# GpSimd normalises tiles 10 to 17, and the first two blocks' banks are emptied before the next statistics

### What is the reference?

```python
h = layer_norm(x) * ln_in_g + ln_in_b            # 2048 x 1024
hc = layer_norm(ctx) * ln_in_g + ln_in_b         # 256 x 1024
u = h * (1 + scale) + shift                      # adaLN; the context has its own scale and shift
p = u @ w_in                                     # the columns x_m (512 of 2464) first
xc = silu(dwconv_centred(x_m, conv_w, conv_b))   # width 3
q, k, v = headwise(xc, w_mq), headwise(xc, w_mk), headwise(x_m, w_mv)
g = concatenate([q, k, v], -1) @ w_gate + b_gate
...                                              # attention, bidirectional mLSTM, output projection, layer norm
```

### What was edited?

GpSimd takes over pairs 5 to 8 (tiles 10 to 17): it adds the epsilon, raises to the power -0.5, negates the mean, and normalises both tiles. Tiles 6 to 9 stay on VectorE and ScalarE. VectorE and ScalarE empty the banks of block 0 and most of those of block 1 before the statistics of tiles 6 to 9. The transposes of pairs 3 and 4 leave block 1's projection and come after block 0's convolution and values; the gates and keys of block 0 come before block 2's projection. The transposes inside the projections of blocks 2 and 3 come after the second and the fourth group of features, not after the first and the second. ScalarE's and VectorE's loops are written as functions; those not shown hold the same instructions as before.

```diff
+    nm = sbx(sm2, "nm", [128, NT])
+    mhalf = sbx(sm2, "mhalf", [128, 2])
...
         if j >= 1:
             groups += [("c", j - 1, f) for f in range(4)]
             groups += [("v", j - 1, f) for f in range(ntile(j - 1))]
-        if j >= 2:
-            groups.append(("g", j - 2, 0))
-            groups += [("k", j - 2, f) for f in range(ntile(j - 2))]
+        if j == 1 or j >= 3:
+            i = 0 if j == 1 else j - 2
+            groups.append(("g", i, 0))
+            groups += [("k", i, f) for f in range(ntile(i))]
     groups += [("gate", 0, 0), ("g", 4, 0)] + [("k", 4, f) for f in range(4)]
...
             for i in range(6, NT):
-                e.wait_ge(v_xn, i - 5)
+                if i < 16:
+                    e.wait_ge(v_xn, i - 5)
+                else:
+                    e.wait_ge(p_xn, i - 15)
                 load(i)
...
-            e.wait_ge(v_xn, 12)
+            eng.memset(mhalf[:], -0.5).then_inc(p_xrs, 1)
+
+            def normalise(i):
+                mean, rs = stats[:, 2 * i:2 * i + 2, 0], stats[:, 2 * i:2 * i + 2, 1]
+                n = 1 + 3 * (i - 5)
+                e.wait_ge(v_ln, 6 * i + 6)
+                eng.tensor_scalar(out=rs, in0=rs, scalar1=LN_EPS, scalar2=1.0, op0=ALU.add, op1=ALU.mult).then_inc(p_xrs, 1)
+                eng.tensor_scalar(out=nm[:, 2 * i:2 * i + 2], in0=mean, scalar1=-1.0, scalar2=1.0, op0=ALU.mult, op1=ALU.mult).then_inc(p_xrs, 1)
+                e.wait_ge(p_xrs, n + 2)
+                eng.tensor_tensor(out=rs, in0=rs, in1=mhalf[:], op=ALU.pow).then_inc(p_xrs, 1)
+                e.wait_ge(p_xrs, n + 3)
+                e.wait_ge(t_tr, 2 * (i - 2) + 2)
+                for t in range(2):
+                    ti = 2 * i + t
+                    eng.tensor_scalar(out=xn[ti % 4], in0=xt[ti % 6], scalar1=nm[:, ti:ti + 1], scalar2=stats[:, ti, 1:2],
+                                      op0=ALU.add, op1=ALU.mult).then_inc(p_xn, 1)
+
+            normalise(5)
             eng.dma_start(out=WBa[:, :, 0:416], in_=win_v[:, :, 0:416]).then_inc(d_wba, 16)
-            e.wait_ge(v_xn, NT)
+            for i in range(6, 9):
+                normalise(i)
+            e.wait_ge(p_xn, 8)
             for i in range(2):
                 eng.dma_start(out=wadag[i], in_=wada_v[:, 4 * i:4 * i + 4, 2048:3072]).then_inc(d_wada[4 + i], 16)
...
             def transposes(i):
-                e.wait_ge(v_xn, 2 * i + 2)
+                if i < 5:
+                    e.wait_ge(v_xn, 2 * i + 2)
+                else:
+                    e.wait_ge(p_xn, 2 * i - 8)
                 e.wait_ge(a_uT, i - 1)
...
                     m.then_inc(t_ring, 1)
-                    if f < 2 and 1 <= j < 4:
-                        transposes(2 * j + 1 + f)
+                    if f in (1, 3) and 2 <= j < 4:
+                        transposes(2 * j + 1 + f // 2)
...
             m.then_inc(t_ring, 1)
-            for j in range(5):
+            project(0)
+            project(1)
+            conv(0)
+            tokens("v", 0)
+            transposes(3)
+            gates(0)
+            tokens("k", 0)
+            transposes(4)
+            for j in range(2, 5):
                 project(j)
-                if j >= 1:
-                    conv(j - 1)
-                    tokens("v", j - 1)
-                if j >= 2:
+                conv(j - 1)
+                tokens("v", j - 1)
+                if j >= 3:
                     gates(j - 2)
                     tokens("k", j - 2)
             conv(4)
...
             gather(2)
-            for j in range(7):
-                if 1 <= j < 4:
-                    gather(2 * j + 1)
-                    gather(2 * j + 2)
-                if j < 3:
-                    rstd(2 * j + 3, 2 * j + 5, 6 + 2 * j)
+            def x_features(j):
+                t0, N, c0 = xcols(j)
+                for f in (0, 2):
+                    g = gno["x", j, f]
+                    e.wait_ge(t_ring, g + 1)
+                    eng.activation(out=xmT[:, f, c0:c0 + N], in_=RING[g % 4][:, 0:N], func=AF.Copy).then_inc(a_ring, 1)
+                    if j in (2, 3):
+                        gather(2 * j + 1 + f // 2)
+
+            def c_features(j):
+                t0, N, c0 = xcols(j)
+                e.wait_ge(d_vecs, 16)
+                for f in range(4):
...
+                                   bias=vecs[:, V_CB + f:V_CB + f + 1]).then_inc(a_ring, 1)
+
+            x_features(0)
+            x_features(1)
+            rstd(3, 5, 6)
+            c_features(0)
+            v_tokens(0)
+            gather(3)
+            k_tokens(0)
+            gather(4)
+            for j in range(2, 7):
...
+                    x_features(j)
+                if j < 6:
+                    c_features(j - 1)
                     v_tokens(j - 1)
-                if j >= 2:
+                if j >= 3:
                     k_tokens(j - 2)
...
             modulate(0)
             modulate(1)
-            for j in range(7):
-                if j < 3:
-                    statistics(2 * j + 3)
-                    statistics(2 * j + 4)
-                if 1 <= j < 4:
-                    modulate(j + 1)
+            def x_feature(j, f):
+                t0, N, c0 = xcols(j)
+                bk = done("x", j, f)
+                eng.tensor_copy(out=xmT[:, f, c0:c0 + N], in_=bk[:, 0:N]).then_inc(v_ring, 1)
...
+            x_feature(0, 1)
+            x_feature(0, 3)
+            x_feature(1, 1)
+            statistics(3)
+            statistics(4)
+            x_feature(1, 3)
+            normalise(3)
+            normalise(4)
+            v_tokens(0)
+            gate_rows(0)
+            k_tokens(0)
+            statistics(5)
+            modulate(2)
+            statistics(6)
+            for j in range(2, 7):
                 for f in (1, 3):
                     if j < 5:
-                        t0, N, c0 = xcols(j)
-                        bk = done("x", j, f)
-                        eng.tensor_copy(out=xmT[:, f, c0:c0 + N], in_=bk[:, 0:N]).then_inc(v_ring, 1)
+                        x_feature(j, f)
                     if j < 3:
-                        normalise(2 * j + 3 + f // 2)
-                if 1 <= j < 6:
-                    t0, N, c0 = xcols(j - 1)
-                    for f in range(1, ntile(j - 1), 2):
-                        bk = done("v", j - 1, f)
-                        eng.tensor_copy(out=Vtm[:, t0 // 128 + f, :, 0:128], in_=bk.rearrange("p (h n) -> p h n", n=128)).then_inc(v_ring, 1)
+                        statistics(7 + f // 2)
+                if j < 4:
+                    modulate(j + 1)
+                if j < 6:
+                    v_tokens(j - 1)
                 if j == 6:
...
+                if j >= 3:
+                    gate_rows(j - 2)
+                    k_tokens(j - 2)
```

More of the change, by code:

```diff
@@ L182, in build_nc @@
     v_ln, a_rs, v_xn = sem("v_ln"), sem("a_rs"), sem("v_xn")
+    p_xrs, p_xn = sem("p_xrs"), sem("p_xn")
     t_tr, a_uT, v_uT = sem("t_tr"), sem("a_uT"), sem("v_uT")
@@ L417, in _ @@
             gather(2)
-            for j in range(7):
-                if 1 <= j < 4:
-                    gather(2 * j + 1)
-                    gather(2 * j + 2)
-                if j < 3:
-                    rstd(2 * j + 3, 2 * j + 5, 6 + 2 * j)
-                if j < 5:
-                    t0, N, c0 = xcols(j)
[L426 to L429, removed]
-                if 1 <= j < 6:
-                    t0, N, c0 = xcols(j - 1)
[L432 to L437, removed]
+            def x_features(j):
[10 more added lines that the diff above has]
+                for f in range(4):
+                    g = gno["c", j, f]
+                    e.wait_ge(t_ring, g + 1)
+                    eng.activation(out=xcT[:, f, t0:t0 + N], in_=RING[g % 4][:, 0:N], func=AF.Silu,
+                                   bias=vecs[:, V_CB + f:V_CB + f + 1]).then_inc(a_ring, 1)
[8 more added lines that the diff above has]
+            for j in range(2, 7):
+                if j < 5:
+                    x_features(j)
+                if j < 6:
+                    c_features(j - 1)
                     v_tokens(j - 1)
-                if j >= 2:
+                if j >= 3:
                     k_tokens(j - 2)
@@ L527, in _, with v_tokens @@
             modulate(1)
-            for j in range(7):
-                if j < 3:
-                    statistics(2 * j + 3)
-                    statistics(2 * j + 4)
-                if 1 <= j < 4:
-                    modulate(j + 1)
+            def x_feature(j, f):
+                t0, N, c0 = xcols(j)
+                bk = done("x", j, f)
+                eng.tensor_copy(out=xmT[:, f, c0:c0 + N], in_=bk[:, 0:N]).then_inc(v_ring, 1)
+            def v_tokens(j):
+                t0, N, c0 = xcols(j)
+                for f in range(1, ntile(j), 2):
+                    bk = done("v", j, f)
+                    eng.tensor_copy(out=Vtm[:, t0 // 128 + f, :, 0:128], in_=bk.rearrange("p (h n) -> p h n", n=128)).then_inc(v_ring, 1)
```

(11 more changed lines are left out.)

### Where does the old version spend its time?

How to read it: one execution, slowest core, us unless ns; L and a number is a source line. 1 busy time by engine, 2 the same in 40 slices (tenths; PEclk the granted TensorE clock), 3 DMA queues, 4 the chain that set the end, 5 groups by cost and what they waited for, 6 DMA issues and landing times.

```text
span 700.6 us, 12750 instructions; the slowest of 8 cores (692.2 to 700.6 us)
## 1 busy us (share of the span) xinstructions
PE 602.1 (86%) x3735; PEld 292.7 (42%) x3735; DVE 474.9 (68%) x1114; ACT 475.9 (68%) x725; POOL 322.1 (46%) x339
## 2 busy tenths in 40 slices
PE   0443889886778999997799999999999999999994
PEld 0332444643434555553344434443344333334441
DVE  2846944347765647776388768876887666657887
ACT  1200574644646556565699999999999999984554
POOL 5000000043333532123245466666777777746997
PEclk9996899879999999999799999999999999999998
DMA  8997633040009430003890011001100210001333
GB/s 189 183 146 217 163 57 65 3 90 0 1 1 157 28 61 1 2 2 37 96 203 31 0 61 32 32 1 60 31 31 30 61 62 31 0 1 60 123 151 150
DMA packets 32754, 46.47 MB, mean 66 GB/s; under 512 B 9232, under 2 KB 23568, under 8 KB 32496
## 3 DMA queue, kind: packets, MB, share of 16 engines
q1 hardware_dynamic: 16816, 31.52, 15.8%
q0 software_dynamic: 15872, 14.14, 13.9%
HBM read 50.37 MB, written 8.39 MB: 84 GB/s over the span
## 4 chain that ended last, share of the span: by engine, by line
PE 49%; ACT 1%; issue 1%; DVE 1%; DVEq 0%; ACTq 0%
PE pair L1346 19%; PE pair L1362 17%; PE pair L1386 7%; PE pair L1330 2%; ACT PT L1419 1%; PE pair L1384 1%; PE pair L1321 1%; PE pair L1316 1%; PE pair L1311 1%; DVEq L1133 0%; DVE st6o L1563 0%; DVE Q L1487 0%; ACT Vp L1130 0%; ACT Kh L1409 0%; DVE qnT L1548 0%
## 5 line engine op out<-in xcount | busy, mean ns | idle before, releaser
L1419 ACT ACTIVATE PT<-pair 128x1024 bf16<-128x1024 f32 x288 | 277.5, 1021 | 14.9 <-PE pair L1346 12.4
L1362 PE MATMUL pair<-PT,Vp 128*128 128x512 bf16 x576 | 171.4, 379 | 0.3 <-ACT PT L1419 0.3
L1346 PE MATMUL pair<-Q,Kh 128*128 128x512 bf16 x288 | 86.7, 383 | 2.6 <-DVE Q L1487 2.2
L1346 PE MATMUL pair<-Q,Kn 128*128 128x512 bf16 x288 | 85.4, 377 | 0.5 <-ACT PT L1419 0.2
L1362 PEld LDWEIGHTS pair<-PT,Vp 128*128 128x128 bf16 x576 | 55.5, 97 | 69.7 <-issue 2.1
L892 ACT ACTIVATE Cs<-Cst,Et 128x129 bf16<-128x129 f32 x128 | 41.1, 394 | 55.6 <-DVE Cst L973 55.6
L696 POOL TENSOR_TENSOR Vw<-Vtm,wt 128x516 bf16<-128x516 bf16 x36 | 37.6, 1048 | 72.9 <-PE pair L820 72.0
L785 PE MATMUL pair<-uT,WBb 128*128 128x512 bf16 x256 | 61.7, 385 | 0.0
L1386 PE MATMUL pair<-wout,ycatT 128*128 128x512 bf16 x256 | 60.5, 379 | 0.0
L278 PE MATMUL pair<-uT,rope 128*128 128x512 bf16 (+1 forms) x160 | 38.5, 403 | 15.7 <-ACT xmT L429 10.8
L1509 DVE RECIPROCAL rden<-rden 128x512 f32<-128x512 f32 x15 | 50.1, 3343 | 0.0
(11 more groups left out here) (242 smaller groups left out, 1159.2 us busy)
## 6 DMA issues: line engine op xcount, KB each, us to landing
extra<-x SPq DMA_DIRECT2D x8, 512.0 KB, 8.3
ycatT<-w_ada POOLq DMA_DIRECT2D x4, 1024.0 KB, 28.4
out<-rope SPq DMA_DIRECT2D x8, 512.0 KB, 2.8
uT<-x SPq DMA_DIRECT2D x7, 512.0 KB, 4.3
out<-qnT SPq DMA_DIRECT2D x7, 512.0 KB, 2.7
Kh<-x SPq DMA_DIRECT2D x6, 512.0 KB, 12.2
qnT<-x SPq DMA_DIRECT2D x4, 512.0 KB, 4.9
WBb<-w_in POOLq DMA_DIRECT2D x2, 1024.0 KB, 8.6
```

Of the source, the lines that this page charges most:

```text
L1346: m = eng.matmul(SC[g % 2][:, 512 * k:512 * k + 512], lhsT=Kp[hp % 2][a][:, kt * 128:kt * 128 + 128], rhs=Qp[P % 2][a][:], start=True, sto ...
L1362: m = eng.matmul(ACC[a], lhsT=Vp[hp % 2][:, kt, 64 * a:64 * a + 128], rhs=PT[g % 3][:, k, :], start=(kt == 0), stop=(kt == NT - 1))
L1419: eng.activation(out=PT[n % 3][:].rearrange("p k t -> p (k t)"), in_=SC[n % 2][:], func=AF.Exp, scale=ATT_SCALE).then_inc(a_exp, 1)
```

### What were the times without the change?

| | |
|---|---|
| time, median of 3 runs | 700.8 us (698.88, 700.8, 746.96) |
| profiled execution | 702.14 us; span of the slowest core 700.6 us, of all cores 692.2 to 700.6 us |
| busy, share of the span | TensorE 86%, VectorE 68%, ScalarE 68%, GpSimd 46% |
| first stage | about 0 to 139 us |
| 50 to 75 us, busy | TensorE 14.2 us of 25, VectorE 15.5, ScalarE 5.3, GpSimd 0; granted clock 0.73 |
| 75 to 105 us, busy | TensorE 25.6 us of 30, VectorE 21.3, ScalarE 20.1, GpSimd 2.8; granted clock 0.94 |
| 105 to 140 us, busy | TensorE 31.2 us of 35, VectorE 14.2, ScalarE 18.7, GpSimd 0.7; granted clock 0.93 |

### Faster or slower?

Run time stayed within half a per cent, down by 0.46%.

The changed kernel takes 697.56 us (median of 7 runs, 696.79 to 698.0) against 700.83 us for the kernel before: a ratio of 0.9954, with a 95% interval of 0.9943 to 0.9964. That is 3.3 us faster. The profiled execution took 697.93 us; its slowest core has a span of 696.4 us. Executions more than 1.5% longer than the fastest of their kernel, such as the 746.96 us ahead, are left out of all ratios; where their cores are on record, one die shows a lower granted clock.

A forecast was written before the change was run, and what follows sets the result against it. Up to 140 us TensorE was taken to wait for tiles to be loaded, normalised, transposed and modulated. 4.4 us gained at block 2, 6 us in all by block 4, gave 694.7 us against 700.8, between 690 and 700.

The forecast's parts named there:

- The schedule by hand: First stage: block 2's projection starts at 76.7 instead of 81.1, blocks 3 and 4 at about 92.8 and 108; 6 us gained.
- block 2 still hangs on the landing of tiles 6 to 9: Ahead of block 2's modulation: the last of these tiles land at 61.0, so their statistics end at about 64.
- these 6 us: From block 4's start to the kernel's end: nothing behind changes and runs in order, so the 6 us arrive in full.
- about 4 us for a pair with its power: GpSimd's normalisation: two passes of 1.2, a power of at most 1.0, two short steps; about 4 us against 1.5.
- The way to a slower kernel: GpSimd's passes stretch to some 5 us beside VectorE, block 4 starts at 128, time 714 us; slower had chance 0.03.

### Why was the prediction right, and where it was too large?

Forecast were 694.7 us, within 690 to 700, and a change of less than 2%; measured were 697.56 against 700.83, 3.3 us and not 6.

**The main cause of the gain** is two parts that need each other. The new order has the convolution, values, gates and keys of block 0 out of the way when block 2 is modulated: from the end of the statistics of tiles 6 to 9 to block 2's projection it was 16.7 to 17.3 us on every core, and is 12.2 to 12.8. GpSimd's passes keep VectorE from losing that lead at blocks 3 and 4. With the passes alone put back on VectorE the kernel takes 699.6 us, with GpSimd's passes alone in the old order 700.1, with both 697.6, against 700.6 before. That it is block 0's work that stood in the way is read from the traces; the parts of the new order were not tried one by one.

The order's gain of about 4.6 us is paid back wherever the tiles land early, because the new order puts these statistics behind a copy that waits for TensorE: they end at 61.9 to 63.9 us on all cores, where they had ended at 56.4 on the core with the earliest tiles and at 63.9 on the one with the latest. The cores on which the tiles land late set the time, so it falls.

**The schedule by hand held for the late core.** It had block 2 modulated at 76.7, blocks 2, 3 and 4 started at 76.7, 92.8 and 108, and the first stage 6 us shorter. Measured on the slowest core after: 76.0, 76.6, 92.6, 108.3. On the core that had been slowest, the first stage went from 138.9 to 132.3 us, 6.6 us.

One step in it agrees by luck: that block 2 still hangs on the landing of tiles 6 to 9, the last at 61.0, so that their statistics end at about 64. (In the rows, 61.04 is the last tile but one; the statistics of the last began at 62.3.) They do end at 63.9 on the slowest core after, but what they wait for is the copy of block 1's second group of features. No core shows a wait of 0.1 us or more for a load there, and with the loads asked for about 3 us earlier they end at 61.6 to 63.8, as without.

**The step that failed** is the last one, that these 6 us "should arrive at the end". Three things were left out:

- The schedule was drawn from the page of the slowest core alone. On the others the first stage had ended at 130.4 to 137.0 us, and there it became 1.0 to 5.4 us shorter, 3.4 on average over all eight. With the late core out of the way, the next ones set the time; which core is late changes from execution to execution, and the slowest core's span, averaged over the runs, fell by 3.2 us, the mean core's by 2.6, the fastest core's by 1.4. That this comes from the landing was shown: asking for tiles 6 to 9 about 3 us earlier takes 2.4 us off the kernel before, and nothing that can be seen off the changed one.
- The page before was of an execution of 702.14 us, 1.3 above the median.
- The second stage became 0.5 to 1 us longer on seven of the eight cores (198.0 to 198.3 before, 198.7 to 199.0 after; on the eighth 196.6 and 199.0). It did so in all kernels with GpSimd's passes, and its cause stays open. On three cores the attention is 1.1 to 1.6 us longer too in the profiled execution of the change; on two of them the granted clock falls once more early in it (0.50 from 336.1 to 339.4 us on core 6). In the changed kernel with the loads asked for earlier it is not longer.

**GpSimd's passes** were rightly priced: about 4 us for a pair with its power (0.76 us for that, not 1.0), ready when the transposes asked. Their worth was misjudged, in that they were taken for a part that adds to the order: the forecast gave the order 4.4 us and the passes the rest of the 6. The order alone gained 1.0 us. With it the passes are worth 2.0 us (699.6 with them back on VectorE against 697.6); in the old order they are worth 0.5 us or nothing (700.07 against 700.6). In the new order VectorE is what block 3 waits for; with the passes back on it, 1.0 us more work lengthens TensorE's wait from 1.0 to 2.2 us on the slowest core, the granted clock falls (0.83 against 1.00 from 91 to 101 us), and the next 16 matmuls take 5.30 us for 3.61, because a part of them runs at the lower of the two levels. On the two cores of eight where the wait was 1.6 and 1.7 us the clock stayed at 1.00. The Trainium skill, "TensorE: Matmul & The Clock Gate", Part 1, says that the slow clock is the resting state and that activity lifts it; the trace agrees, for the 16 matmuls behind those took 3.62 us again.

**The way to a slower kernel** that was named, passes of 5 us beside VectorE, did not come: six of the eight took 1.19 us and two 1.67.

### What carries over to other kernels?

Before a gain is read off the page of the slowest core, look up the same step on the other cores: if they differ, as by 7.5 us here in the end of one pair of statistics, an order that suits the late core can cost the early ones as much, and the time falls only to the next core. Work that waits for a transfer is best placed where it can run as soon as the data lands; putting it behind a copy that waits for another engine makes all cores alike, and alike late (another place for it in the new order was not tried). Work taken from an engine is worth more than its length where it keeps TensorE's wait short enough that the clock stays up.

### What did the runs show of the hardware?

- TensorE's granted clock stayed at 1.00 around waits of 1.00 us (all eight cores of the changed kernel) and of 1.58 and 1.70 us (two cores with the passes back on VectorE) ahead of 16 matmuls, which took 3.61 us. It fell around waits of 2.04 to 2.42 us (the six other cores), and the same 16 took 5.1 to 5.3 us.
- A pass of GpSimd of 128x1024 float32 took 1.19 us, but 1.67 us for the two that ran beside VectorE's modulation (bf16, 0.33 us an instruction), at 75 and 92 us. The Trainium skill, "SBUF — State Buffer", section "SBUF: two separate sides", says that GpSimd and VectorE's faster modes hold a shared pair of ports in turn, the other one blocked; the half microsecond fits that, though no run here isolates it; VectorE's eight instructions took 2.65 us beside such a pass and 2.67 without.
- The landing of the same four tiles differed by 7.5 us between the cores of one execution of the kernel before (the statistics of the last of them, which waited for it or came right behind it, started at 54.8 on one core and at 62.3 on another), though the loads were asked for within 2.0 us of each other.
